# A hybrid mLSTM / HGRN2 layer on eight cores: matrix multiplies carried across the ends of stages

### What does this kernel compute?

```python
xn = rmsnorm(x, g_norm)
xm, zm, om, fh, qh, ih, zh = split(xn @ w_in)          # 7 x 1024 columns
# mLSTM group, 4 heads (key 128, value 256)
xc = silu(causal_conv4(xm));  q, k = xc @ w_q, xc @ w_k;  v = xm @ w_v
gates = concat(q, k, v) @ w_gate + b_gate               # 4 input, 4 forget gates
hm = layernorm(num / max(|den|, exp(-m)))               # num, den from a chunked recurrence over C, n, m
hm = (hm * sigmoid(om) + m_skip * xc) * silu(zm)
# HGRN2 group, 8 heads (128 x 128 state S)
S_t = diag(f_t) S_(t-1) + (1 - f_t) v_t^T;  o_t = S_t^T silu(q_t)
oh = rmsnorm(o) * silu(zh)
y = rmsnorm(x + concat(hm, oh) @ w_out) * g_final
```

### Which lines change?

TensorE no longer waits at stage ends: it raises the semaphore (`stage_arrive`) and goes on; the other four engines still meet, with TensorE's arrival counted. So that its next work is safe, all rings share one list of last readers. On TensorE, `gate_sums` and three of the four first `zo` move from the start of mLSTM to the end of HGRN, ahead of the last `tr_o` (in pass 1 also ahead of the four last `hs_update`); `conv_rows` moves into `mlstm`, on ACT behind `gate_in`. In mLSTM's step 32 the output projection of tile 0 (in pass 0 also of tile 1), and in pass 1's step 34 that of tiles 1 and 2, stand ahead of the step's `m_tr`. `out_proj` goes on from there; it splits a tile's 16 matmuls in two parts and waits before the second for `m_mix` of the tile's unit. In pass 0 the norm of pass 1 starts at the fifth tile instead of the first. ACT does `num_copy` ahead of `m_state`; in pass 0 the numerators alternate between banks 4 and 5. SP loads the first three rows for Y (in pass 0 also two rows of x for the norm) as soon as the last tile's matmuls are done, and gfin last; it no longer waits for the last state writes at the end of HGRN, and in pass 0 only for y's first five tiles. The waits for what was left open stand later (DVE in `gates`, POOL in `hgrn`, SP at the very end). A few buffers move in SBUF, so that the early loads lie over buffers that are done with.

```diff
...
     ended = sig("stage_ended")
-    ring = Ring("psum", list(range(6)), table)
+    left = {}
+    ring = Ring("psum", list(range(6)), table, left)
...
         e.wait_ge(ended.sem, 5 * (k + 1))
+    def stage_arrive(e, k):
+        e.drain().then_inc(*ended.up(k))
...
                 w = min(n, 1024 - c0)
+                e.wait_ge(*a_conv.at(p, 7, u))
+                e.wait_ge(*v_xm.at(p, 7, u))
+                if p + u == 0:
+                    e.wait_ge(*v_fold.at("GI"))
...
             first = p == 0 and i == 0
-            b = hbank(ringN, ("n", p, h, i), a_out, p, h, i)
+            b = hbank(ringN[p], ("n", p, h, i), a_out, p, h, i)
...
             nu = len(units(p))
-            e.wait_ge(*g_head.at(p))
-            gate_sums(p)
-            for c in range(2):
-                for w in "zo":
-                    zo(p, 0, c, w)
+            if p == 1:
+                conv_rows()
+            zo(p, 0, 1, "o")
...
                 tok(p, 0, i)
-            for A in range(37):
+            e.wait_ge(*g_head.at(p))
+            for A in range(35):
...
                     zo(p, k, c, w)
+                if A == 32:
+                    y_first(p, 0)
+                    if p == 0:
+                        y_first(p, 1)
+                if A == 34 and p == 1:
+                    y_first(p, 1)
+                    y_first(p, 2)
...
                     m_out(p, h, i)
+            stage_arrive(e, END["mlstm%d" % p])
+        def y_part(p, i, hf, part):
+            if part == 0:
+                b, free = ring.take(("y", p, i, hf), (v_fin, p, i, hf))
+                if free is not None:
+                    e.wait_ge(*free[0].at(*free[1:]))
+            else:
+                b = ring.of("y", p, i, hf)
+                e.wait_ge(*g_out.at(p, 3, "mix", unit_of(p, i)))
+            wo = woB if hf else woA
+            for kc in range(8 * part, 8 * part + 8):
+                src_ = mixB if kc < 8 else XA
+                m = e.matmul(banks[b][:, :], lhsT=src_[:, kc % 8, i * 128:(i + 1) * 128], rhs=wo[:, (kc + 8) % 16, :],
+                             start=kc == 0, stop=kc == 15)
+            if part == 1:
+                m.then_inc(*p_fin.up(p, i, hf))
+        def y_first(p, i):
+            if i == 0:
+                e.wait_ge(*d_woA.at(p))
+                e.wait_ge(*v_post.at(p, 7, "mix", len(units(p)) - 1))
+            y_part(p, i, 0, 0)
+            y_part(p, i, 0, 1)
...
                         norm(p, i)
-                    e.wait_ge(*v_norm.at(p, i, "xnT"))
+                e.wait_ge(*v_norm.at(p, units(p)[u][3] - 1, "xnT"))
...
                     hs_out(h)
+            gate_sums(p)
...
                     hs_update(7, q4)
+            for c, w in ((0, "z"), (0, "o"), (1, "z")):
+                zo(p, 0, c, w)
...
                 tr_o(p, 7, u)
+            stage_arrive(e, END["hgrn%d" % p])
...
         def out_proj(p):
-            for hf, wo in enumerate((woA, woB)):
-                e.wait_ge(*(d_woB if hf else d_woA).at(p))
-                for i in range(tiles(p)):
-                    b = bank(("y", p, i, hf), v_fin, p, i, hf)
-                    for kc in range(16):
-                        src_ = mixB if kc < 8 else XA
-                        m = e.matmul(banks[b][:, :], lhsT=src_[:, kc % 8, i * 128:(i + 1) * 128], rhs=wo[:, (kc + 8) % 16, :],
-                                     start=kc == 0, stop=kc == 15)
-                    m.then_inc(*p_fin.up(p, i, hf))
-                    if p == 0 and hf == 0 and i > 0:
-                        norm(1, i - 1)
-                    elif p == 0 and hf == 1 and i < 2:
-                        norm(1, 7 + i)
-                    elif p == 0 and hf == 1 and i == 2:
+            done = 2 if p == 0 else 3
+            for i in range(done, 4 if p == 0 else 3):
+                y_part(p, i, 0, 0)
+                y_part(p, i, 0, 1)
+            for part in range(2):
+                for i in range(4 if p == 0 else 3, 6):
+                    y_part(p, i, 0, part)
+            if p == 0:
+                norm(1, 0)
+            for hf in range(2):
+                if hf == 1:
+                    e.wait_ge(*d_woB.at(p))
+                for i in range(6 if hf == 0 else 0, tiles(p)):
+                    y_part(p, i, hf, 0)
+                    y_part(p, i, hf, 1)
+                    n = 8 * hf + i
+                    if p == 0 and n < 14:
+                        norm(1, n - 5)
+                    elif p == 0 and n == 14:
...
             hgrn(p)
-            stage_end(e, END["hgrn%d" % p])
-            if p == 1:
-                conv_rows()
             mlstm(p)
-            stage_end(e, END["mlstm%d" % p])
             out_proj(p)
-            stage_end(e, END["fin%d" % p])
+            stage_arrive(e, END["fin%d" % p])
...
                 e.wait_ge(*g_out.at(p, hb, "hn", units(p)[ub][3] - 1))
-            b = 5 if i == 8 else ringN.of("n", p, h, i)
+            b = 5 if i == 8 else ringN[p].of("n", p, h, i)
...
             gate_in(p)
+            if p == 1:
+                conv_rows()
...
                 h2, i2 = divmod(A - 1, 8)
-                if A < 32:
-                    m_state(p, h, i)
...
                         num_copy(p, h2, 8)
+                if A < 32:
+                    m_state(p, h, i)
...
                         e.wait_ge(*(a_fin.at(p, i - 1, hf) if i > 0 else a_fin.at(p, tiles(p) - 1, 0)))
-                    if p == 0 and (hf == 0 or i == 0):
-                        norm(1, i if hf == 0 else 8)
-                        e.wait_ge(*a_norm.at(1, i if hf == 0 else 8))
+                    n = 8 * hf + i
+                    if p == 0 and 4 <= n < 13:
+                        norm(1, n - 4)
+                        e.wait_ge(*a_norm.at(1, n - 4))
...
             stage_end(e, END["hgrn%d" % p])
-            if p == 1:
-                conv_rows()
...
             step(e.tensor_tensor(out=AG[:, 0:W], in0=IG[:, 0:W], in1=GN[:, 0:W], op=ALU.add), "AG")
+            if p == 1:
+                e.wait_ge(*d_ssto[0].at(7))
+                e.wait_ge(*d_ssto[1].at(7))
...
                 for i in range(tiles(p)):
-                    if p == 0 and (hf == 0 or i == 0):
-                        norm_in(1, i if hf == 0 else 8)
+                    n = 8 * hf + i
+                    if p == 0 and 4 <= n < 13:
+                        norm_in(1, n - 4)
...
                                     ).then_inc(*v_fin.up(p, i, hf))
-                    if p == 0 and hf == 0 and i > 0:
-                        norm_out(1, i - 1)
-                    elif p == 0 and hf == 1 and i < 2:
-                        norm_out(1, 7 + i)
-                    elif p == 0 and hf == 1 and i == 2:
+                    if p == 0 and 5 <= n < 14:
+                        norm_out(1, n - 5)
+                    elif p == 0 and n == 14:
...
                 e.memset(QpH[:], 0.0).then_inc(*g_hs.up("QpH"))
+                e.wait_ge(*d_y[1].at(0, 7))
...
             e.memset(v1[:, :, 256:257], 1.0)
-            for q in range(2):
-                e.memset(vS[q][:, 256:257], 1.0)
+            e.memset(vS[0][:, 256:257], 1.0)
+            e.memset(vS[1][:, 256:257], 1.0).then_inc(*g_head.up(p))
...
             e.memset(bigm[:, :].rearrange("p (c t) -> p c t", t=8)[:, :, 0:1], -1e30).then_inc(*g_gate.up(p))
-            e.memset(one4[:], 1.0).then_inc(*g_head.up(p))
...
                     e.dma_start(out=sSo_d[bs, 7].rearrange("b k v -> k b v"), in_=Sst[hf][:]).then_inc(*d_ssto[hf].up(7))
-                e.wait_ge(*d_ssto[0].at(7))
-                e.wait_ge(*d_ssto[1].at(7))
-                e.wait_ge(*d_pS.at(7))
...
                     e.wait_ge(*d_csto[gi % 3].at(gi))
+            e.wait_ge(*p_scan.at(p, 3, 7, "c"))
+            if p == 1:
+                e.wait_ge(*p_samp.at(3, "c", 15))
+            for i in range(3):
+                e.dma_start(out=Y[:, i, :], in_=x_d[x_row(p, i)]).then_inc(*d_yx[i].up(p))
+            if p == 0:
+                for i in range(2):
+                    e.dma_start(out=xtO[i][:], in_=x_d[x_row(1, i)]).then_inc(*d_x[i].up(1, i))
             stage_end(e, END["mlstm%d" % p])
+            for i in range(3, tiles(p)):
+                e.dma_start(out=Y[:, i, :], in_=x_d[x_row(p, i)]).then_inc(*d_yx[i].up(p))
+                if i == 5 and p == 0:
+                    e.dma_start(out=xtO[2][:], in_=x_d[x_row(1, 2)]).then_inc(*d_x[2].up(1, 2))
             e.dma_start(out=gfin[:], in_=gfin_d).then_inc(*d_gfin.up(p))
-            for i in range(9):
-                if i < tiles(p):
-                    e.dma_start(out=Y[:, i, :], in_=x_d[x_row(p, i)]).then_inc(*d_yx[i].up(p))
-                if p == 0:
-                    if i > 2:
-                        e.wait_ge(*v_norm.at(1, i - 3, "xsb"))
+            if p == 0:
+                for i in range(3, 9):
+                    e.wait_ge(*v_norm.at(1, i - 3, "xsb"))
                     e.dma_start(out=xtO[i % 3][:], in_=x_d[x_row(1, i)]).then_inc(*d_x[i % 3].up(1, i))
```

(18 more changed lines are left out.)

21 lines of the change are left out of this document (11 added, 10 removed).

### Where does the old version spend its time?

How to read it: one execution, slowest core, us unless ns; L and a number is a source line. 1 busy time by engine, 2 the same in 40 slices (tenths; PEclk the granted TensorE clock), 3 DMA queues, 4 the chain that set the end, 5 groups by cost and what they waited for, 6 DMA issues and landing times.

```text
span 1295.9 us, 22311 instructions; the slowest of 8 cores (1280.4 to 1295.9 us)
## 1 busy us (share of the span) xinstructions
PE 966.9 (75%) x5354; PEld 508.2 (39%) x5354; DVE 689.0 (53%) x1610; ACT 534.0 (41%) x1134; POOL 374.2 (29%) x458
## 2 busy tenths in 40 slices
PE   3989878875788763887987778877646767777397
PEld 2446434432344321443454444544433433334143
DVE  4333555552455653462356676666425576777425
ACT  3554555553453330343554555555324322232023
POOL 4121323222114443100123333333231354454400
PEclk9997999996797876898988898988767887897599
DMA  9261221221413233922513433334324434222273
GB/s 208 74 114 17 36 46 35 33 34 17 65 34 50 34 50 87 275 99 65 98 27 91 96 90 64 78 79 98 84 64 91 100 97 119 70 82 70 90 176 146
DMA packets 78807, 106.36 MB, mean 82 GB/s; under 512 B 4731, under 2 KB 63739, under 8 KB 78558
## 3 DMA queue, kind: packets, MB, share of 16 engines
q0 software_dynamic: 16960, 39.85, 19.3%
q1 hardware_dynamic: 61726, 65.08, 15.8%
HBM read 117.78 MB, written 26.98 MB: 112 GB/s over the span
## 4 chain that ended last, share of the span: by engine, by line
PE 46%; DVE 19%; issue 16%; ACT 10%; POOL 4%; DMA 3%; DVEq 2%; POOLq 1%; ACTq 1%; SPq 0%
PE bank L610 19%; PE bank L786 7%; PE bank L656 5%; DVE s_AC L1519 3%; PE bank L705 2%; PE bank L642 2%; DMA s_xtO<-x 2%; DVE s_t1t L1402 1%; PE bank L450 1%; DVE s_SG L1572 1%; DVE s_CF L1349 1%; POOL s_SQ L1824 1%; DVE s_st L1365 1%; PE bank L492 1%; DVE s_t1t L1407 1%
## 5 line engine op out<-in xcount | busy, mean ns | idle before, releaser
L610 PE MATMUL bank<-s_xnT,s_wr 128*128 128x384 bf16 (+1 forms) x1920 | 446.1, 387 | 90.6 <-ACT s_QS L970 26.8
L610 PEld LDWEIGHTS bank<-s_xnT,s_wr 128*128 128x128 bf16 x1920 | 192.5, 106 | 280.6 <-issue 170.9
L1047 ACT ACTIVATE s_Stt<-s_SG,s_Rt 128x128 f32<-128x128 f32 x120 | 48.1, 401 | 207.0 <-DVE s_SG L1572 187.8
L1824 POOL TENSOR_TENSOR s_SQ<-s_Oh 128x384 bf16<-128x384 f32 (+1 forms) x40 | 38.2, 955 | 199.3 <-ACT s_Oh L1059 179.4
L1777 POOL DMA_DIRECT2D s_wr<-w_seq x60 | 35.5, 591 | 202.0 <-PE bank L610 125.1
L1572 DVE SCALAR_TENSOR_TENSOR s_SG<-s_SG,s_Rt,bank 128x128 f32<-128x128 f32 x128 | 43.9, 343 | 76.2 <-PE bank L709 43.8
L905 ACT ACTIVATE s_Cd<-s_CF,s_DECb 128x257 bf16<-128x257 f32 x60 | 30.7, 512 | 113.7 <-DVE s_CF L1349 113.7
L1519 DVE TENSOR_TENSOR_SCAN s_AC<-s_msk,s_A 128x384 f32<-128x384 bf16 (+1 forms) x40 | 42.4, 1059 | 44.8 <-ACT s_A L988 44.7
L705 PE MATMUL bank<-s_Stt,s_QMf 128*128 128x128 f32 x240 | 58.6, 329 | 10.1 <-ACT s_Stt L1047 9.9
L1815 POOL TENSOR_TENSOR s_QMf<-s_QS,s_A 128x512 f32<-128x512 bf16 (+2 forms) x40 | 45.4, 1143 | 67.9 <-ACT s_Rt L1001 54.4
L1928 POOL TENSOR_TENSOR s_XA<-s_t1t,s_zb 128x768 bf16<-128x768 f32 (+1 forms) x20 | 36.6, 1829 | 97.8 <-DVE s_t1t L1407 62.9
(11 more groups left out here) (261 smaller groups left out, 2018.4 us busy)
## 6 DMA issues: line engine op xcount, KB each, us to landing
s_wr<-w_seq POOLq DMA_DIRECT2D x60, 512.0 KB, 5.6
s_Y<-x SPq DMA_DIRECT2D x17, 512.0 KB, 14.0
y<-s_Y SPq DMA_DIRECT2D x17, 512.0 KB, 2.7
s_Sst<-sS SPq DMA_DIRECT2D x16, 512.0 KB, 5.0
sSo<-s_Sst SPq DMA_DIRECT2D x16, 512.0 KB, 4.1
s_Cst<-sC SPq DMA_DIRECT2D x16, 512.0 KB, 4.0
sCo<-s_Cst SPq DMA_DIRECT2D x16, 512.0 KB, 3.0
s_xtO<-x SPq DMA_DIRECT2D x9, 512.0 KB, 11.8
```

The costliest lines, as they stand in the source:

```text
L610: m = e.matmul(banks[b][:, 0:n], lhsT=wr[:, slot, k, :], rhs=xnT[:, k, c0:c0 + n], start=k == 0, stop=k == 7)
L1047: e.activation(func=AF.Copy, out=Stt[i % 2][:], in_=SG[:, h, :], scale=Rt[h % 2][:, i:i + 1]).then_inc(*a_tile.up(p, h, i, "St"))
L1824: e.tensor_tensor(out=SQ[:, 0:t1 - t0, :], in0=Oh[:, o:o + t1 - t0, :], in1=Oh[:, o:o + t1 - t0, :], op=ALU.mult).then_inc(*g_post.up(p, h ...
```

### What were the times without the change?

| | |
|---|---|
| median of 3 executions | 1298.72 us (1294.74 to 1341.01) |
| the profiled execution | 1297.39 us |
| its span on core 7, the slowest | 1295.9 us |
| spans of the 8 cores | 1280.4 to 1295.9 us |
| busy in the span | PE 966.9, DVE 689.0, ACT 534.0, POOL 374.2 us |
| mean granted TensorE clock, core 7 | 0.863 of full speed |

### What was expected?

Bound by the tile's round trip between engines (pass 1's loop), with TensorE nearly idle at stage ends. Terms 5.6+5-2.5+8.1+3.9+2.6+8+0.6 = 31.3, off 1297.4, gave 1266 us; range 1250 to 1287.

### Did it help?

New time over old: 0.9636, so faster.

The changed kernel took **1247.76 us** (median of 4 runs, 1245.07 to 1262.61), the kernel before 1297.76 beside it: a ratio of 0.9636, with a 95% interval of 0.9551 to 0.9722.

The account below looks back on a forecast made before the run.

Parts of the forecast that it names:

- Tile loop, numerators first: mLSTM tile loops: numerator copy moved ahead shortens waits, little on the chain; gain 5 in pass 0, 8 in pass 1.
- Rival C: Tile loops pay in full, 12 and 20 us, as waits vanish and TensorE keeps 2.4 GHz; 1247 us, chance 0.10.
- Rival E: Tile loops: state copy behind numerator copy on ACT gets later each tile, 24 us in all; 1303 us, chance 0.06.
- Rival D: Output projections pay nothing, the second half of the weights being as late as before; 1278 us, chance 0.14.
- the projection of pass 0: Output projection, pass 0: weights' second half lands at about 32, stage ends at 76.5 instead of 84.6; gain 8.1.
- Rival B: Tile loops: numerators first is hidden, only the stage ends pay, 18 us; 1279 us, chance 0.20.
- End of HGRN, pass 1: Stage ends at about 968, ACT's Ln starts at 971.6 instead of 974.2; gain 2.6 (-2 to 6).
- three `zo` (3.9): End of HGRN, pass 1: three gate projections on TensorE, behind the state updates and ahead of the first transpose, take 3.9 us.
- Ends of pass 0: End of HGRN: Ln at 332.1 instead of 337.7, gain 5.6; end of mLSTM: last transposes queued behind, loss 2.5.
- Last projection: End of mLSTM, pass 1, and projection: stage ends 5.4 later, weights land 25.5 after it; gain 0.6 (-4 to 6).

Follow-up runs that it names:

- a1: Changed kernel with only ScalarE's two copies per tile turned back, state's copy first, numerators' second: 1284.47 us, ratio 0.9899.
- a2: Kernel before with only the numerators' copy moved ahead of the state's copy: 1258.06 us, ratio 0.969.
- c1: Kernel before with six more 128-column matmuls per tile in pass 0's loop, ahead of TensorE's wait for the scores: 1301.67 us, ratio 1.0034.
- b1: Changed kernel with the copy of each tile's numerators done twice on ScalarE: 1250.27 us, ratio 0.9634.
- b4: Changed kernel with gate sums between the last head's state groups and the three gate projections behind the stage's arrival at the ends of HGRN: 1233.86 us, ratio 0.9517.
- b2: Changed kernel with the output projection's first tiles (two in pass 0, three in pass 1) back at the projection's start: 1238.88 us, ratio 0.9557.

### Why was the prediction right and where it missed?

**Tile loop, numerators first: the step that failed, and the two terms that were mis-sized.** The forecast said "little of this is on the chain" and took 5 and 8 us. It measured 16.4 and 23.9; `a1` and `a2` show that the order of the copies alone makes them (14.1 and 23.5 one way, 14.3 and 23.8 the other; the 2 us that are left in pass 0 I did not trace). Only four and six of TensorE's waits and some short ones were priced in it, and TensorE's idle time did fall by about as much, 6.3 and 9.6. What was left out is all else: TensorE's busy time, which fell with its stalls, and in pass 1 the work of VectorE, GpSimd and ScalarE that left the chain (table under `c1`). Granted clock 0.84 on core 0 means that it ran at 1.2 GHz for 0.32 of 136.2 us, 43.6, and 0.92 that it did so for 0.16 of 118.5, 19.0. Half of the difference is 12.3, and the busy time fell by 11.5. In pass 1 the same sum gives 17.1 for a measured 15.0. The Trainium skill (TensorE: Matmul & The Clock Gate, "Terms") prices cold time in the same way, as the time at the lower clock times the share of pulses withheld; 12.3 against the measured 11.5 agrees with it, and 17.1 against 15.0 roughly. This accounts for TensorE's busy time; what part of the 40.3 us it is worth is not shown.

**Rival C named the clock and came nearest on the loops (32 of 40.3), and got 0.10.** Its right total is luck: 8.3 too little in the loops and 5.7 too much at the stage ends nearly cancel. The reason given for it was the clock of 0.85; what was not done was to turn that number into microseconds, as in the lines above. That the clock falls when the waits come back was shown by `a1` (0.92 to 0.85 by two swapped lines). That the clock is what shortened the loops, as C had it, is not shown, and in pass 1 the chain speaks against it.

**Rival E** fell by `b1`: the slack holds a whole further copy. **Rival D** fell: the projection of pass 0 gained 5.4, and the weights landed 33 and 26 us after the stages' ends (medians over the eight cores of the profiled execution; 43 and 30 before), near the 32 and 25.5 computed. **Rival B** fell with the loops.

**End of HGRN, pass 1**: the step that said "three `zo` (3.9)" took a warm clock for granted; they took 5.74, and with them every step behind them. That the chain through TensorE, GpSimd's last unit and its decays sets this end was seen; what was not is that it could be taken off it, 9.6 us in pass 1 (`b4`).

**Ends of pass 0**: right in kind, each 1 to 3 us off. For HGRN the piece that was missing is the wait of the sums for ScalarE, 1.30 us. The three projections ahead of the transposes, which the forecast did price, cost more than that: `b4` puts them behind the arrival, and the stretch falls from 21.0 to 15.9.

**Last projection**: the landing was right, and so was the small gain. But the forecast did not ask what the tiles moved ahead buy if the weights bind. They buy nothing, and cost 9 us over both passes (`b2`).

### What carries over to other kernels?

A wait that other engines share is worth more than what one engine idles in it: here the order of two copies was worth 38.7 us, while TensorE's idle time in the loops fell by 17 (`a2`, mean over eight cores). Before a forecast, follow the chain through several tiles and count what leaves it on every engine. Where TensorE's granted clock in a loop is well below 1, also work out half of the time at 1.2 GHz: it bounds what faster matmuls could give, and whether they give it depends on how much of the chain is TensorE's. When an engine makes two results from two sources, let it make first the one that is ready first and is waited for. Before work is moved ahead of a stage's end, look at what the stage behind it waits for: if it is a transfer that is asked for at that end, everything that delays the end is lost, and it is the transfer that has to move.

### What did the runs show of the hardware that was not expected?

- GpSimd's arrival at a stage's end (a drain) came only when its own two transfers had landed, 0.4 to 0.6 us after the second on all eight cores: at 495.9 us on core 0, with its last product done at 487.25. With the arrival issued ahead of them the stage ended at 480.5, and the queue's packets went on passing.
- Six more matmuls per tile, at least 10.9 us of work, cost a loop only 2.4 us (`c1`), with the granted clock up from 0.84 to 0.89.
- A whole further copy of 128x257 per tile on ScalarE cost 3.1 us in one loop and nothing in the other (`b1`).
